# A two-layer streaming encoder on eight cores: the last query rotation moved behind a K/V unit, the read-out split around the output blocks, norms folded further, finer first loads, and the result stored in three parts

## What was changed

`UNREAD`, the number of ones-matmuls before the first real one, goes from 31 to 13. The last query rotation becomes a step of its own behind the first K/V unit of the list after `project`. The output blocks 4 to 7 (attention's half) and the eight read-out steps are interleaved: blocks 4 and 5, reads 0 to 3, blocks 6 and 7, reads 4 to 7. The gain of the first norm gets its own small tile `GMIX` and transfer, issued first; the first two u blocks come in halves and the first context chunk in four parts; the large constants are issued later. VectorE evicts two tiles of the second chunk earlier. GpSimd folds the squares of five norms to one tile instead of three, and the matmul by ones runs once instead of three times. The result is scaled and stored as four, three and one tiles.

```diff
--- before.py
+++ after.py
@@ -50,7 +50,8 @@
 YW = CC - Y0
 BLK = 1024
 RING, WIDE = 6, 8
-UNREAD = 31
+UNREAD = 13
+Y_STORES = ((0, 4), (4, 3), (7, 1))
 QBANK = (3, 4, 5, 6, 3, 4, 3, 4)
 NEG = -1e30
 
@@ -95,7 +96,7 @@
         return out
     s = [("squares", 0), ("u", 0), ("rstd", 0), ("squares", 1)] + kv(2) + [("u", 1), ("squares", 2), ("rstd", 1)] + kv(2) + [("u", 2), ("rstd", 2)]
     assert KV_FIRST == len(KV_UNITS) - len(left)
-    s += [("project",)] + kv(1) + [("transpose",)]
+    s += [("project",)] + kv(1) + [("rotate",), ("transpose",)]
     n = 0
     for i in range(NT + 1):
         s += [("turned", i - 1)] if i else []
@@ -107,9 +108,8 @@
     assert n == 16
     for r in range(READS):
         s += (kv(1) if r in KV_SCAN else []) + [("within", r)]
-    s += kv(len(left) - 2) + [("out_b",)]
-    for r in range(READS):
-        s += [("read", r)]
+    s += kv(len(left) - 2) + [("out_b", 4), ("out_b", 5)] + [("read", r) for r in range(4)]
+    s += [("out_b", 6), ("out_b", 7)] + [("read", r) for r in range(4, READS)]
     s += kv(1) + [("to_features",)] + kv(1) + [("gate",)]
     return s
 
@@ -125,7 +125,7 @@
 
     s = [("in", y) for y in INPUTS[:HELD]]
     for x in SCHEDULE:
-        s += {"kv": lambda: [KV_UNITS[x[1]]], "v_pair": lambda: [KV_UNITS[x[1]], KV_UNITS[x[1] + 1]], "project": lambda: [("in", y) for y in INPUTS[HELD:]], "out_b": lambda: [("out", k) for k in range(4, 8)],
+        s += {"kv": lambda: [KV_UNITS[x[1]]], "v_pair": lambda: [KV_UNITS[x[1]], KV_UNITS[x[1] + 1]], "project": lambda: [("in", y) for y in INPUTS[HELD:]], "out_b": lambda: [("out", x[1])],
               "gate": lambda: [("glu", 0), ("glu", 1)] + [("out", k) for k in range(4)]}.get(x[0], list)()
     for l in (0, 1):
         if l:
@@ -193,6 +193,7 @@
         COL = place("COL", [P, NCOL])
         IDENT, ONES = place("IDENT", [P, P]), place("ONES", [P, P])
         EPSC = place("EPSC", [P, 1])
+        GMIX = place("GMIX", [P, KT])
         RHO8 = place("RHO8", [P, 16])
         SMALL = place("SMALL", [P, 4, 16])
         ring_off = cursor[0]
@@ -320,11 +321,12 @@
 
 
         w_ld = [sem(f"w_loaded{s}") for s in range(WIDE)]
-        w_used, wu_ld, w_gain = sem("w_used"), [sem(f"u_weights_loaded{t}") for t in range(HELD)], sem("w_times_gain")
+        w_used, wu_ld, w_gain = sem("w_used"), [sem(f"u_weights_loaded{t}") for t in range(HELD + 2)], sem("w_times_gain")
         w_gain_pool = sem("ring_w_times_gain")
         mask_ld = sem("mask_loaded")
         const_ld, mem_ld, bc_ld, attn_ld = sem("const_loaded"), sem("mem_loaded"), sem("b_c_loaded"), sem("attn_loaded")
         x_ld, own_ld = [sem(f"x_loaded{c}{h}") for c in range(3) for h in range(2)], sem("own_x_loaded")
+        x0_ld, gain_ld = [sem(f"first_x_loaded{p}") for p in range(4)], sem("gain_loaded")
         ready, par_vec, par_kr, par_pe, par_act = (sem(x) for x in ("ready", "par_vec", "par_impulse", "par_transposed", "par_bt_copied"))
         par_kt = sem("par_impulse_tokens")
         kv_copy, kv_out, kv0_out = sem("kv_copied"), [sem(f"kv_out{x}") for x in range(3)], sem("kv0_out")
@@ -390,12 +392,13 @@
             dv.memset(EPSC[:], 1e-6).then_inc(ready, 1)
             dv.memset(ONES[:], 1.0).then_inc(ready, 1)
             do = chain(par_vec)
+            dv.wait_ge(gain_ld, 16)
+
+            for t, ld, k, n in ((0, 0, 0, 4), (0, 1, 4, 4), (1, 2, 0, 4), (1, 3, 4, 4), (2, 4, 0, 8), (3, 5, 0, 8)):
+                dv.wait_ge(wu_ld[ld], 16)
+                w = WU[t][:, k * P:(k + n) * P].rearrange("p (k c) -> p k c", k=n)
+                dv.tensor_tensor(w, w, GMIX[:, k:k + n].unsqueeze(2).to_broadcast([P, n, P]), ALU.mult).then_inc(w_gain, 1)
             dv.wait_ge(const_ld, 32)
-
-            for t in range(HELD):
-                dv.wait_ge(wu_ld[t], 16)
-                w = WU[t][:].rearrange("p (k c) -> p k c", k=KT)
-                dv.tensor_tensor(w, w, col("g_mix0", 0, KT).unsqueeze(2).to_broadcast([P, KT, P]), ALU.mult).then_inc(w_gain, 1)
             R = [AS[:, k, :] for k in range(17)]
 
             def cmul(out_r, out_i, ar, ai, br, bi, t1, t2, t3, t4):
@@ -503,6 +506,8 @@
 
             spread(0, 2)
             spread(0, 3)
+            spread(1, 0)
+            spread(1, 1)
 
             def pw(x, j):
                 return x[:, :, j:j + 8].unsqueeze(3).to_broadcast([P, 16, 8, 16])
@@ -538,8 +543,6 @@
                 do(dv.tensor_copy(CRD[rr, :, c], CR[rr]))
                 do(dv.tensor_scalar(NCID[rr, :, c], CI[rr], -1.0, None, ALU.mult))
             t = [T3[:].rearrange("p t i c -> p (t i c)")[:, 256 * k:256 * k + 256].rearrange("p (t w) -> p t w", t=16) for k in range(4)]
-            spread(1, 0)
-            spread(1, 1)
             cmul(BBR[:], BBI[:], b16(fr), b16(fi), BR[:], BI[:], *t)
             spread(1, 2)
             spread(1, 3)
@@ -835,10 +838,10 @@
             norm("fin", "g_fin", "f1", NTH["down", 1, FT - 1], 6)
             dv.wait_ge(*na["fin"].at("rs"))
             dv.wait_ge(*nv["fin"].at("xg2"))
-            for h in range(2):
-                x = slice(4 * h, 4 * h + 4)
+            for k, w in Y_STORES:
+                x = slice(k, k + w)
                 for a0, n, b0 in ((HALO, PART_A, HALO), (AW, PART_B, B0)):
-                    dv.tensor_tensor(YF[:, x, b0:b0 + n], XG[:, x, a0:a0 + n], RSTD[:, a0:a0 + n].unsqueeze(1).to_broadcast([P, 4, n]), ALU.mult).then_inc(y_scaled, 1)
+                    dv.tensor_tensor(YF[:, x, b0:b0 + n], XG[:, x, a0:a0 + n], RSTD[:, a0:a0 + n].unsqueeze(1).to_broadcast([P, w, n]), ALU.mult).then_inc(y_scaled, 1)
 
         @block.tensor
         def _(pe):
@@ -970,12 +973,14 @@
                 s0 = PCH[c].start
                 for t in range(4):
                     n = 4 * c + t
-                    if c == 0:
-                        pe.wait_ge(w_gain, t + 1)
                     if n >= 6:
                         pe.wait_ge(*pv.at(f"u{(n - 6) % 4}{'ab'[(n - 6) // 4]}"))
                     for k in range(KT):
-                        if t == 0 and k % 4 == 0:
+                        if c == 0 and k % 4 == 0:
+                            pe.wait_ge(w_gain, 2 * t + k // 4 + 1 if t < 2 else t + 3)
+                        if c == 0 and t == 0 and k % 2 == 0:
+                            pe.wait_ge(x0_ld[k // 2], 16)
+                        elif t == 0 and k % 4 == 0:
                             pe.wait_ge(x_ld[2 * c + k // 4], 16)
                         mm = pe.matmul(PS[:, n % 6, 0:cols], WU[t][:, k * P:(k + 1) * P], XC[:, k, s0:s0 + cols], start=k == 0, stop=k == KT - 1)
                     mm.then_inc(u_done, 1)
@@ -1012,6 +1017,9 @@
                 rotate("Rq1", 7, ROW, 0, ["qr1"])
                 rotate("Rq2", 6, ROW, 1, ["qr2", "qs0"])
                 impulse_turned()
+
+            def last_rotation():
+
                 rotate("Rq3", 7, ROW, 0, ["qr3", "qs1"])
 
             qf = Q[:].rearrange("p j t -> p (j t)")
@@ -1110,11 +1118,11 @@
                     mm = pe.transpose(PS[:, 4 + j // 4, (j % 4) * P:(j % 4 + 1) * P], YG[:, j].rearrange("p g h -> p (g h)"), IDENT[:])
                 mm.then_inc(y_feat, 1)
 
-            def out_b():
-
-                pe.wait_ge(yc_made, 2)
-                for k in range(4, 8):
-                    rows(("out", k), YC[:, k - 4, :], k == 4, 0)
+            def out_b(k):
+
+                if k == 4:
+                    pe.wait_ge(yc_made, 2)
+                rows(("out", k), YC[:, k - 4, :], k == 4, 0)
 
             def gate():
 
@@ -1132,7 +1140,7 @@
                 pe.wait_ge(glu, 3)
                 closing_rows(("out", 2), YA[:, 2, :], ("out", 3), YA[:, 3, :], (glu, 4), 0, "out")
 
-            steps = {"kv": kv_unit, "v_pair": v_pair, "u": inputs_u, "project": project, "transpose": transposes, "scores": scores, "turned": turned,
+            steps = {"kv": kv_unit, "v_pair": v_pair, "u": inputs_u, "project": project, "rotate": last_rotation, "transpose": transposes, "scores": scores, "turned": turned,
                      "values": values, "inputs": block_inputs, "within": within, "read": read_out, "to_features": to_features, "out_b": out_b, "gate": gate}
             pe.wait_ge(ready, 2)
             for _ in range(UNREAD):
@@ -1148,9 +1156,8 @@
                             pe.wait_ge(*na[q].at(f"sq{k // 3}"))
                         mm = pe.matmul(PS[:, 7, h:RW], ONES[:], SQ[:, k, h:], start=k == 0, stop=k == KT - 1)
                 else:
-                    pe.wait_ge(folded[q], 2)
-                    for k in range(3):
-                        mm = pe.matmul(PS[:, 7, h:RW], ONES[:], SQ[:, k, h:], start=k == 0, stop=k == 2)
+                    pe.wait_ge(folded[q], 4)
+                    mm = pe.matmul(PS[:, 7, h:RW], ONES[:], SQ[:, 0, h:], start=True, stop=True)
                 mm.then_inc(nt[q], 1)
 
             def xg(h):
@@ -1321,12 +1328,23 @@
                 sp.dma_start(XC[:, 4 * h:4 * h + 4, PCH[c]], a["ctx"][:, 4 * h:4 * h + 4, PCH[c]]).then_inc(x_ld[2 * c + h], 16)
 
```

(47 more changed lines are left out.)

## The program it belongs to

```python
def rms_norm(x, g):
    xf = x.astype(F32)
    y = xf * lax.rsqrt(jnp.mean(xf * xf, axis=-1, keepdims=True) + EPS)
    return (y * g.astype(F32)).astype(x.dtype)
...
    kv = jnp.einsum('bmd,lde->lbme', mem_prompt, xattn_wkv)
...
        h = rms_norm(x, p['norm_mix'][layer])
        if layer % 2 == 0:
            proj = h @ p['w_in_even'][e]
            u = proj[..., :o0]
            q = rope(proj[..., o0:o1].reshape(bsz, seq, N_HEADS, HEAD_DIM), pos)
            k = rope(proj[..., o1:o2].reshape(bsz, seq, N_KV_HEADS, HEAD_DIM), pos)
            v = proj[..., o2:].reshape(bsz, seq, N_KV_HEADS, HEAD_DIM)
            y_a, h_re, h_im = s5_mixer(u, ssm_re[e], ssm_im[e], ...)
            y_b = swa_attention(q, k, v, ...)
            x = x + jnp.concatenate([y_a, y_b], axis=-1) @ p['w_out_even'][e]
        else:
            x = x + (gate_b * z_conv) @ p['w_out_odd'][o]
        h = rms_norm(x, p['norm_xattn'][layer])
        x = x + cross_attention(h, mem_k[layer], mem_v[layer], p['xattn_wq'][layer], p['xattn_wo'][layer])
        h = rms_norm(x, p['norm_ffn'][layer])
        f, cf = conv_ffn(h, conv_ffn_prev[layer], p['ffn_w_up'][layer], p['ffn_conv_w'][layer], p['ffn_w_down'][layer])
        x = x + f
    y = rms_norm(x, p['norm_final'])
```

## Baseline

| | kernel before |
|---|---|
| median of 3 runs (lowest, highest) | 660.87 us (660.73, 661.2) |
| profiled execution, its own time | 661.3 us |
| its span on the slowest core (1) | 659.5 us |
| spans of cores 0 to 7 | 653.8, 659.5, 654.7, 658.2, 655.0, 656.2, 658.0, 656.0 us |
| granted clock, core 0 / core 1 | 0.998 / 0.994 |
| PE busy (matmuls) | 646.9 us, 98%, 5008 instructions |
| DVE, ACT, POOL busy | 338.1 us (51%), 117.5 us (18%), 107.1 us (16%) |
| chain that ended last | PE 85%, DVE 9%, DMA 2%, issue 1% |

### One profiled run, no edit

The page is one execution under the profiler, slowest core; times in us unless marked ns, Lnnn a source line. Parts: engine busy times, 40 slices in busy tenths (PEclk is TensorE's granted clock), DMA queues, the critical chain, the costliest instruction groups (busy, mean ns, idle before and its releaser), DMA issues.

```text
span 659.5 us, 12232 instructions; the slowest of 8 cores (653.8 to 659.5 us)
## 1 busy us (share of the span) xinstructions
PE 646.9 (98%) x5008; PEld 591.0 (90%) x5008; DVE 338.1 (51%) x980; ACT 117.5 (18%) x353; POOL 107.1 (16%) x124
## 2 busy tenths in 40 slices
PE   8999999999999989999999999999999999999997
PEld 7576679787878879989999999999999899999996
DVE  1899995664899501532533333453354154443334
ACT  1141002423400104121110111110011231111112
POOL 1577505007770000101000000010010010000000
PEclk9999999999999989999999999999999999999999
DMA  8990669999348776987999988888898489898981
GB/s 228 314 284 1 152 213 220 163 260 286 114 128 205 241 211 211 303 287 256 273 319 285 317 286 288 272 279 289 284 271 246 130 271 294 289 291 292 293 277 39
DMA packets 48551, 159.28 MB, mean 242 GB/s; under 512 B 6512, under 2 KB 12160, under 8 KB 47488
## 3 DMA queue, kind: packets, MB, share of 16 engines
q1 hardware_dynamic: 39312, 136.26, 66.0%
q0 software_dynamic: 3456, 15.29, 10.0%
q10 hardware_dynamic: 5728, 6.95, 3.6%
HBM read 150.05 MB, written 9.35 MB: 242 GB/s over the span
## 4 chain that ended last, share of the span: by engine, by line
PE 85%; DVE 9%; DMA 2%; issue 1%; ACT 1%; SPq 1%; ACTq 0%; DVEq 0%
PE PS L861 42%; PE PS L884 18%; PE PS L938 7%; PE PS L899 3%; DMA WU<-in_w 2%; PE PS L872 2%; PE PS L923 2%; PE PS L980 1%; PE PS L1178 1%; PE PS L1216 1%; DVE PR L402 1%; PE PS L1073 1%; PE PS L876 1%; PE PS L1028 1%; DVE AS L417 1%
## 5 line engine op out<-in xcount | busy, mean ns | idle before, releaser
L861 PE MATMUL PS<-XG,W 128*128 128x134 f32 (+3 forms) x1888 | 226.6, 278 | 0.0
L861 PEld LDWEIGHTS PS<-XG,W 128*128 128x128 f32 x1888 | 221.8, 189 | 0.1
L884 PE MATMUL PS<-HID,W 128*128 128x136 f32 (+2 forms) x768 | 95.3, 277 | 0.0
L884 PEld LDWEIGHTS PS<-HID,W 128*128 128x128 f32 x768 | 91.2, 189 | 0.0
L786 DVE TENSOR_TENSOR G<-PS,RSTD 128x106 f32<-128x106 f32 (+1 forms) x44 | 11.7, 266 | 125.6 <-PE PS L861 119.5
L980 PE MATMUL PS<-XC,WU 128*128 128x384 f32 (+1 forms) x192 | 58.5, 461 | 2.5 <-DVE UJ L461 1.6
L861 PE MATMUL PS<-MR,W 128*128 128x256 f32 x256 | 58.1, 382 | 0.0
L980 PEld LDWEIGHTS PS<-XC,WU 128*128 128x128 f32 x192 | 35.9, 189 | 24.0 <-DVE UJ L461 2.3
L861 PEld LDWEIGHTS PS<-MR,W 128*128 128x128 f32 x256 | 47.8, 190 | 8.9 <-issue 1.8
L938 PE MATMUL PS<-W,MR 128*128 128x256 f32 x224 | 49.6, 381 | 0.0
L938 PEld LDWEIGHTS PS<-W,MR 128*128 128x128 f32 x224 | 42.2, 190 | 7.6 <-issue 1.9
(11 more groups left out here) (303 smaller groups left out, 767.0 us busy)
## 6 DMA issues: line engine op xcount, KB each, us to landing
W<-in_w SPq DMA_DIRECT2D x244, 512.0 KB, 5.4
KVB<-in_smemkv POOLq DMA_DIRECT2D x4, 1024.0 KB, 10.8
XC<-in_ctx SPq DMA_DIRECT2D x4, 768.0 KB, 17.5
scratch_uj<-UJ ACTq DMA_DIRECT2D x4, 532.0 KB, 7.7
UG<-scratch_uj POOLq DMA_DIRECT2D x8, 266.0 KB, 16.9
WU<-in_w SPq DMA_DIRECT2D x4, 512.0 KB, 13.6
out_memkv<-KVS ACTq DMA_DIRECT2D x8, 256.0 KB, 8.8
TMR<-scratch_tm POOLq DMA_DIRECT2D x1, 2048.0 KB, 12.3
```

The source lines that it names most:

```text
L861: mm = pe.matmul(out, w[:, k * P:(k + 1) * P], rhs(k), start=k == 0, stop=k == KT - 1)
L884: mm = pe.matmul(acc(o, h), w[:, o * P:(o + 1) * P], x, start=first and o % 3 == 0, stop=closes is not None, skip_group_check=True)
```

## A guess before measuring

TensorE, busy 98% of the span, was taken as the bound: only its waits, work and clock count. Terms -5 -2.5 -1.5 +2.3 sum to -6.7 us, giving 654.2 us, range 651.0 to 657.5.

## Timing with the edit

Change in run time: +1.1%.

| | before | changed |
|---|---|---|
| median, both timed side by side | 661.13 us | 669.21 us (all executions); those in the ratio 667.9 to 669.2 us |
| ratio | | 1.0108, 95% interval [1.0096, 1.0121] |
| profiled execution, its own time | 661.3 us | 668.08 us |
| span of the slowest core | 659.5 us (core 1) | 666.1 us (core 7) |
| spans of cores 0 to 7 | 653.8 to 659.5 us | 664.5, 662.5, 665.8, 660.8, 663.7, 665.4, 663.2, 666.1 us |

The change makes the kernel 1.1% slower, some 7 us.

The account below looks back on a forecast made before the run.

Parts of the forecast that it names:

- the fold: In five norms, dropping two of three ones-matmuls saves 0.58 us each; GpSimd's added 0.45 us each nearly fit: -2.5 us.
- The step on the start: Finer transfers and fewer idle matmuls gain nothing beyond the eviction; VectorE's chain frees the third chunk's bank at 68.42 us.
- The rotation: Transposes wait for VectorE's impulse copy behind the moved last rotation; work previously hidden by the K/V unit stands open: +2.3 us.
- The read-out: Output blocks between burst halves remove most of core 1's 5.8 us of gap and slow K/V unit: -5 us.
- the early eviction: VectorE's earlier eviction removes TensorE's 1.56 us wait at 78.60 us, in the third chunk: -1.5 us.
- the three stores: At the run's end, a third store issue and a smaller last transfer cancel: 0.
- The prediction's own way to slower: Gap returns elsewhere with clock loss, GpSimd's additions delay norms, TensorE idle 5-8 us starts cold: 662 us; slower 0.04.

## Looking back

### Why the prediction was wrong

It forecast 654.2 us with 93% for faster; the kernel took 667.9 to 669.2 us, ratio 1.0108 [1.0096, 1.0121]. Three parts of the change lose more than the others gain. The time went to three new waits of TensorE: for GpSimd's full fold of the squares (4.5 us in five norms), for VectorE's eviction ahead of the third chunk of the input u (1.5 to 5.4 us, then a lower clock on seven cores), and for the impulse response behind the moved rotation (2.1 us). The prediction had the first as a gain, the second as zero, and only the third as a loss.

**The step that failed most: the fold, forecast as a gain of 2.5 us.** It was a loss of 4.3 us. The argument was that two fewer ones-matmuls save 0.58 us in each of five norms, and that two more additions of about 0.45 us each fit ahead of the total. The size of an addition was right: 0.98 us for the pair at the norms before the feed-forward parts, where the wait is about 0.4 us. At the two norms ahead of the cross attentions VectorE starts a blend of 128x2048, 2.85 us long, just before GpSimd comes to the new additions. There the pair takes 2.9 us, and TensorE waits 1.5 and 1.9 us. The blend stood in the timeline before, right beside the last fold, and the prediction did not cost it. The saving was too large as well: two thirds of 0.87 us, the busy time of six instructions that overlap. The start of the next instruction moved from 0.70 to 0.34 us behind the total's, so a norm saves 0.36 us and five save 1.8. On every core 4.5 us of waits, less 1.8 us, and 0.9 us that was not traced further make 3.6 us. On half of the cores the clock fell behind the fourth norm's wait: 32 instructions took 5.48 us instead of 3.82. Added alone to a kernel with a ratio of 0.993, the full fold brought it to 1.0006 [0.9993, 1.0019], about 5 us. The Trainium skill, SBUF — State Buffer, section "Who interferes with whom", says that a VectorE operation with two SBUF inputs and a GpSimd operation that reads SBUF contend for a shared pair of ports, and that this is an exclusive lock. By that rule neither new addition can run until the blend ends, and the trace agrees: the pair ends at 271.09 us, 0.84 us after the blend's end at 270.25.

**The step on the start, forecast as neutral because VectorE's chain sets the time.** The limit was named rightly; it was taken as fixed. The chain ended 3.0 us later in the mean of the cores (eviction at 69.9 instead of 66.9 us). Its first operation came 1.2 us later, and the other 1.8 us are that its small operations ran beside GpSimd's additions: on one core five of them took 2.64 instead of 1.02 us, and over the whole chain the time above each operation's shortest rose from 20.3 to 22.0 us, nearly all of it in operations that overlap one of GpSimd's. TensorE, earlier than before, then stood idle 4.76 us on the slowest core, and the next 32 instructions took 10.49 instead of about 8 us, at a granted clock of 0.78. In the mean of the cores that is +2.9 us up to the third chunk and 2.0 us behind it. With the start of before and all else changed, the ratio fell from 1.0108 to 1.0066 [1.0041, 1.009], about 2.8 us of the slowest core. With the large constants issued early but the finer transfers kept, five cores still waited 3.3 to 4.8 us and three 0.7 to 1.6 us. What of the start delays VectorE's first operation, the finer transfers, their order or the fewer idle matmuls, was not separated. That first operation also varies by itself: in a second profile of the changed kernel it came at 20.5 us in the mean, instead of 21.4 us, and on the four cores that kept their clock the waits were as long.

**The rotation, forecast as a loss of 2.3 us, was right in kind and nearly in size.** The new wait is 2.14 us on the copy of the impulse and its sum, which VectorE does only behind that rotation's sine and sum. The stretch that holds it is 2.5 us longer in the kernel with the start of before than in the one with only the gaining parts, earlier eviction, split read-out and three stores (44.6 and 42.1 us). Not forecast: behind this wait cores 3 and 6 lost clock, 1.7 us each.

**The read-out, forecast as -5 us, had the right sign but was sized on one core.** The gap behind the burst of tiny matmuls (2.97 us on core 1) and the slow unit behind it (6.37 us, then 3.77) went, as forecast. Core 1 got 5.5 us (from transposes to features 136.4 us, then 130.9), core 0 got 1.1 us, the mean 2.6 us. The metric is the slowest core, and once that core is repaired another one is the slowest. Together with the early eviction (forecast -1.5 us, measured -1.7 in its stretch) and the three stores (forecast 0: from the last total to the end 7.0 and 7.1 us), the gaining parts alone took 655.0 to 656.1 us, ratio 0.993 [0.9906, 0.9954]: 4.6 us where the two terms had 6.5.

In sum, mean of the cores: read-out -2.6, eviction -1.7, rotation +2.5, start +4.9 (2.9 and 2.0), fold +4.3, together some +7.5 us. The forecast had -5, -1.5, +2.3, 0 and -2.5. The parts of the stretch from the third chunk to the transposes (eviction, rotation, and 2.0 us of the start) are differences between kernels; the start's 2.0 us agree with the first half of the chunk, 10.0 us in the mean instead of 8.0. The prediction's own way to slower, with 4%, named three things. Additions that hold up every norm did come. TensorE did lose clock by the start, but at 67 to 83 us, behind its wait for VectorE, and not between 5 and 8 us. The gap that only moves did not come in the changed kernel.

### What to carry to other kernels

Work moved to GpSimd should be costed with what VectorE runs in the same microseconds, not with the last similar addition: look on the timeline for a long VectorE operation next to it. Where VectorE's chain sets the time, as at the third chunk here, an earlier TensorE gained nothing: its own wait grew to 4.76 us, the clock fell behind it, and GpSimd's additions moved onto the chain. A row of several overlapping matmuls is not the price of leaving one out: read from start to next start. Size a repair on every core, since the slowest one is only the first in the row.

### What the runs showed of the hardware

- VectorE's operations on 128x16 elements take about 0.17 us, and many of those that overlap a GpSimd addition 0.9 us: the same six took 1.22 us at one place and 3.38 us at another of the kernel before (core 7, L417).
- A burst of 128 tiny matmuls in 2.65 us was followed on every core by 1.2 to 3.0 us in which TensorE waited for nothing that the profile shows. Split in two with 3.96 us of other matmuls between, none of the eight cores of the changed kernel had that gap. It isn't gone for good: with the same split, core 0 had 1.68 us in the kernel with only the gaining parts, and cores 2 and 5 had 0.8 and 1.1 us in the one with the start of before. That the fetching of instructions is the cause is a guess, not shown. The kernel before has a queue of kind "instruction" with 40 packets and 0.66 MB, some 16 KB each, and a second one with 15 packets of 8 KB. The Trainium skill, Runtime: NRT & Kernel Launch, section "Instruction fetch mechanics", says that a sequencer fetches its program by its own DMA queue in blocks of 16 KiB; the packets of the first queue agree in size, those of the second don't.
- Idle TensorE and clock, as granted: 2.97 us idle on core 1, then 0.61 in 240 to 246 us; 1.2 us idle on core 0 at the same place, clock 1.00 behind it; 4.76 us idle, then 0.78. After a wait of 1.93 us at the fourth norm four cores of the changed kernel took 5.48 us for 32 instructions and four took 3.82. After 2.14 us ahead of the transposes two of eight cores lost 1.7 us.
